# Finer width classes for the experts of a top-2-of-8 mixture

### What is the reference?

```python
logits = (xt @ router).astype(jnp.float32)
top_v, top_i = lax.top_k(logits, TOP_K)                  # 2 of 8
probs = jax.nn.softmax(top_v, axis=-1)
combine = jnp.einsum('nk,nke->ne', probs, jax.nn.one_hot(top_i, N_EXPERTS))
for e in range(N_EXPERTS):
    out = out + combine[:, e:e + 1] * _swiglu(xt, w_gate[e], w_up[e], w_down[e])
# _swiglu: (silu(h @ w_gate) * (h @ w_up)) @ w_down, hidden width 1,408
```

### What does the change do?

The step is 16 tokens in place of 32, and the list of widths in steps is another one. In tokens, the widths before were 128, 160, 192, 224, 256, 320, 384, 448, 512, 576 and 640. After, they are 128, 144, 160, 176, 192, 208, 224, 256, 320, 384, 448, 512, 576 and 640: fourteen bodies in place of eleven. The scratch table `over`, from which the steps are counted, has 8 x 39 entries in place of 8 x 19 and lies in another scratch buffer.

```diff
-        STEP = P // 4
+        STEP = P // 8
...
             NS = T // STEP
-            over = area[:, 400:400 + NE * (NS - 1)].rearrange("p (n b) -> p n b", n=NE)
+            over = tmp[:, 0, 0:NE * (NS - 1)].rearrange("p (n b) -> p n b", n=NE)
...
-            WIDTHS = (4, 5, 6, 7, 8, 10, 12, 14, 16, 18, 20)
+            WIDTHS = (8, 9, 10, 11, 12, 13, 14, 16, 20, 24, 28, 32, 36, 40)
             assert WIDTHS[0] == P // STEP and WIDTHS[-1] == T // STEP
```

### What does the profiler show before the change?

How to read it: one execution, slowest core, us unless ns; L and a number is a source line. 1 busy time by engine, 2 the same in 40 slices (tenths; PEclk the granted TensorE clock), 3 DMA queues, 4 the chain that set the end, 5 groups by cost and what they waited for, 6 DMA issues and landing times. The chain is left out here.

```text
span 2739.6 us, 47944 instructions
## 1 busy us (share of the span) xinstructions
PE 2422.4 (88%) x20469; PEld 1983.8 (72%) x20470; DVE 945.8 (35%) x1681; ACT 715.1 (26%) x1157; POOL 284.0 (10%) x453
## 2 busy tenths in 40 slices
PE   6999678979799999979996789875999999999992
PEld 4555468878799999945554688774987444999992
DVE  1634236653522222227232456432121000222225
ACT  1142242232421122131512522333121000222224
POOL 3300001211300000100000012013011000111102
PEclk8999989989999999989998999897999999999996
DMA  6122140022323223121122300213664221877773
GB/s 225 52 57 62 59 155 7 3 63 93 95 77 90 62 70 97 57 77 54 54 62 82 124 6 3 71 54 129 208 204 135 77 94 59 289 263 274 231 247 120
DMA packets 209592, 290.46 MB, mean 106 GB/s; under 512 B 22179, under 2 KB 159733, under 8 KB 209396
## 3 DMA queue, kind: packets, MB, share of 16 engines
q1 hardware_dynamic: 191635, 264.90, 29.9%
q0 software_dynamic: 15456, 22.10, 2.4%
q10 hardware_dynamic: 2304, 0.53, 0.1%
HBM read 289.55 MB, written 29.36 MB: 116 GB/s over the span
## 5 line engine op out<-in xcount | busy, mean ns | idle before, releaser
L2637 PE MATMUL psum<-h_after,ring 128*128 128x128 f32 (+3 forms) x2816 | 480.1, 334 | 11.6 <-ACT h_after L2704 6.0
L2637 PEld LDWEIGHTS psum<-h_after,ring 128*128 128x128 f32 x2816 | 394.3, 194 | 97.5 <-issue 96.4
L2653 PE MATMUL psum<-u_closing,ring 128*128 128x128 f32 (+3 forms) x1408 | 236.6, 331 | 0.0
L769 PE MATMUL psum<-h_after,ring 128*128 128x512 f32 (+1 forms) x832 | 228.9, 438 | 7.7 <-PEq L656 7.7
L769 PE MATMUL psum<-h_first,ring 128*128 128x512 f32 (+1 forms) x832 | 229.5, 438 | 5.0 <-PEq L542 5.0
L2653 PEld LDWEIGHTS psum<-u_closing,ring 128*128 128x128 f32 x1408 | 193.6, 191 | 42.1 <-issue 41.8
L2785 DVE TENSOR_TENSOR u_closing<-work_closing,psum 128x640 f32<-128x640 f32 x88 | 72.3, 821 | 403.7 <-PE psum L2637 398.3
L769 PEld LDWEIGHTS psum<-h_after,ring 128*128 128x128 f32 x832 | 127.3, 193 | 108.9 <-issue 108.4
L769 PEld LDWEIGHTS psum<-h_first,ring 128*128 128x128 f32 x832 | 127.4, 193 | 106.8 <-issue 106.3
L1990 PE MATMUL psum<-ffn_trunk_high,ffn_weights_high 128*128 128x320 f32 x704 | 162.4, 312 | 9.9 <-DVE ffn_trunk_low L2423 9.8
L2711 ACT ACTIVATE work_closing<-psum 128x640 f32<-128x640 f32 x88 | 61.9, 704 | 381.6 <-PE psum L2637 381.6
(11 more groups left out here) (571 smaller groups left out, 3629.9 us busy)
## 6 DMA issues: line engine op xcount, KB each, us to landing
ring<-in_w_ada_dram SPq DMA_DIRECT2D x96, 512.0 KB, 4.5
ring<-in_moe_w_gate_dram SPq DMA_DIRECT2D x88, 512.0 KB, 4.3
ring<-in_moe_w_up_dram SPq DMA_DIRECT2D x88, 512.0 KB, 4.3
ring<-in_moe_w_down_dram SPq DMA_DIRECT2D x64, 704.0 KB, 5.5
ring<-in_w_in_dram SPq DMA_DIRECT2D x52, 512.0 KB, 3.7
ring<-in_ffn_w_gate_dram SPq DMA_DIRECT2D x22, 512.0 KB, 3.8
ring<-in_ffn_w_up_dram SPq DMA_DIRECT2D x22, 512.0 KB, 3.7
ring<-in_ffn_w_down_dram SPq DMA_DIRECT2D x16, 704.0 KB, 4.5
```

Source lines behind the costliest of these rows:

```text
L769: ins = nc.tensor.matmul(psum[0:m, n % 4, c0:c1], w[:, k, :], h[:, k, c0:c1], start=(k == 0), stop=(k == KD - 1))
L2637: ins = nc.tensor.matmul(psum[:, i % 4, c0:c1], w[:, k, :], h[:, k, c0:c1], start=(k == 0), stop=(k == KD - 1))
L2653: ins = nc.tensor.matmul(psum[:, m % 4, c0:c1], w[:, k, :], hidden[k][:, c0:c1], start=(k == 0), stop=(k == FT - 1))
```

### How long did it take before?

| what | before |
|---|---|
| time, median of 3 runs | 2731.36 us (2722.75 to 2739.3) |
| the profiled execution: time, span | 2741.31 us, 2739.6 us |
| TensorE busy (matmuls) | 2422.4 us, 88% of the span |
| VectorE, ScalarE, GpSimd busy | 945.8, 715.1, 284.0 us |
| matmuls of gate and up (L2637) | 480.1 us busy |
| matmuls of down (L2653) | 236.6 us busy |
| mean granted TensorE clock | 0.941 |

### What happened to the run time?

About level: a run takes 0.32% more time than it did.

The change made the kernel slower by a little: 2740.59 us median of 20 runs (2730.0 to 2749.4) against 2729.49 us of the kernel before on the same chips (20 runs, 2720.81 to 2746.66). The ratio is 1.0032, with a 95% interval from 1.0016 to 1.0048: 4 to 13 us more, where 6 us less had been forecast.

A forecast was written before the change was run, and what follows sets the result against it. TensorE was taken to bound the mixture of experts, working without a gap inside each expert while everything else waits. A 7.0 us gain less 1 us of costs gave 2731.36 - 6 = 2725.4 us, range 2716 to 2736 us.

The forecast's parts named there:

- one expert of eight drops one step: In the mixture of experts, the second expert, with 163 tokens, goes from 192 to 176 columns; the other seven keep their widths.
- this is worth 7.0 us: In an expert's matmuls, 16 fewer columns save 2.35 us in down and 4.7 us in gate and up.
- the longer chain of tests costs nothing: Ahead of each expert, a width test costs next to nothing: gaps were 5.61 us after three tests, 5.12 after nine.
- I take off 1 us for both: Allowance of 1 us against the gain, for longer chains of width tests and the finer count of steps on VectorE.
- the finer count: Counting steps on VectorE is a larger comparison where other engines end later; it shares a 1 us allowance with the tests.
- The rival named in the prediction: At expert transitions, 160's code falls far behind the tests: 5 us more for two or three, about 2737 us; no separate chance.

### Why was the prediction wrong?

The forecast was 2725.4 us, 6 us less; the kernel became slower by 4 to 13 us.

**That one expert of eight drops one step: right.** The counts had been read from the packets of the indirect stores as 182, 163 and at least 145 tokens. After the change the trace shows widths of 192, 176 and 160 for these three, and the others unchanged at 128 and 512.

**That this is worth 7.0 us: right.** The price of 16 columns was taken as half the step between widths 192 and 160, and the second expert's gate, up and down went from 86.2 to 79.2 us. In a second trace, where the granted clock was lower at its start, they took 81.2.

**That the longer chain of tests costs nothing: right for expert seven, and here the sum still went wrong.** With its three tests kept and only its body's code put back to second place, the gap before expert seven was 2.07 us. The step that failed was "I take off 1 us for both": it priced the tests and the finer count, and the place of the bodies' code, which the three new bodies shift, had no term in the sum. The 1 us was read from gaps before experts two and three, 5.61 us after three tests and 5.12 after nine. Both gaps were already the long kind, so they said nothing of an expert that still had the short kind. Expert seven, at width 160, had 1.9 us in the kernel before; its row was in the same timeline. The three new bodies were laid in the order of their widths, so 144 came between 128 and 160, and the gap before expert seven became 5.5 us. In place of 1 us, the two sets of runs show some 13 to 18 us lost (6 and 11 us slower by the medians, and the 7 us gained on top), of which this place in the code accounts for about 6 by the traces.

**The main cause of the outcome is the place of the bodies' code in TensorE's program.** With the same widths, tests and count, and only the order of the code changed so that the bodies which run come first, the kernel took 2724.18 us, 0.9969 (0.9952 to 0.9986) of the kernel before; in the order of the change the ratio was 1.0032 and, in a second set of runs, 1.0021. Three more results agree. With 160 alone put back to second place the kernel took 2735.59 us on a chip where the changed one took 2740.1. With three bodies added to the kernel before that no expert ever chooses, the ratio was 1.0023 (1.0003 to 1.0044). With the code of 160 and of the unused 224 exchanged in the kernel before, it was 1.0026 (1.001 to 1.0042).

**How the displaced code costs time.** In a second trace of the changed kernel, with 160 third, TensorE took 10.87 us from the last matmul of expert six's down projection to the first of expert seven's gate and up, in place of 6.46 with 160 second; behind that the granted clock was 0.75 over 10 us and gate and up took 50.41 in place of 48.05 us. Together 6.8 us, against the 7.0 gained. Over all traces the cost of the two parts was 59.4 to 61.5 us with 160 third or fourth and 54.5 to 56.9 with it second. The wait is there each time. The slower matmuls are not: the first trace of the changed kernel had 48.05 us behind its long gap, and the kernel before had 49.70 behind its short one. Expert one, whose body at 192 moved from third to fifth, took 101.2 to 102.0 us in the four kernels with the bodies in that place and 98.2 and 100.1 in the two with it third and the rest as before: some 2 us more.

The instruction queue, q8, shows the fetches. In each of the 17 gaps of 4.8 us or more between two experts, over all eight traces, at least one of its packets starts inside the gap; of the shorter ones the gap of 2.57 us has one too, and those of 1.2 to 2.1 us have none. At the start of expert seven, first in the second trace of the changed kernel (2525 to 2537 us), then with 160 second (2512 to 2524 us); columns are packets, megabytes and share:

```profile
q8 instruction: 2, 0.03, 1.0%
```

```profile
q8 instruction: 1, 0.02, 0.5%
```

And between experts one and two, in the kernel before (1961 to 2008 us, gap of 5.61 us) and with 160 and 224 exchanged (1957 to 2003 us, gap of 1.20 us):

```profile
q8 instruction: 5, 0.08, 0.8%
```

```profile
q8 instruction: 1, 0.02, 0.3%
```

Of the two packets at expert seven in the changed kernel, one came at 2528.8 us, inside the gap of 2526.6 to 2531.6; the one packet with 160 second came at 2519.8 us, after the transposes had begun at 2519.62. In the last fence the single packet came at 1959 us, long before the branch. So the long gaps are those in which TensorE's next code had still to be brought in. The Trainium skill states in "Runtime: NRT & Kernel Launch", section "Instruction fetch mechanics", that code comes in blocks of 16 KiB, that the prefetch is sequential, and: "A taken branch whose target isn't in the current 2-page window forces a DMA fetch of the target page before execution can continue". The trace agrees with the stall and with the size of the blocks (0.08 MB in 5 packets), but not with a window of two blocks: in the kernel before, four packets came while expert four, the first at 128 columns, ran (2338 to 2381 us), and none from there to the end of expert six, which ran the same body. The same section gives TensorE's instruction memory as 2,048 instructions. That fits better, if a record stands for an instruction: a body at 128 columns leaves some 1,100 records of matmuls and weight loads.

**The rival named in the prediction came true.** It said that the 160 body falls among the far ones and that the time is then about 2737 us. The range ended just below that, at 2736 us, for want of the row that would have raised it: the 1.9 us before expert seven. Its mechanism was right, its number partly luck. It had 5 us for each of two or three transitions; what grew was one gap, by 3.6 us, with a break of 1.1 us in expert one, and the rest of the loss goes with a lower granted clock (0.9402 against 0.9437 over the second set of runs), which it left out.

**What stays open.** Taken over the traces, the mixture of the changed kernel (783.3 and 788.6 us) is on average only 1.5 us longer than that of the kernel before and of the one with the finer count alone (783.6 and 785.4), while the runs say 4 to 13 us in one set and 1 to 10 in the other. One trace of each kernel can't close that: in traces with the same code ahead of the mixture, the mixture began anywhere from 1886.6 to 1898.9 us. The runs put the rest to the clock, 0.0035 lower on average, and not to a line. With 160 alone put back, the kernel was level with the one before (0.9997, 0.998 to 1.0015), though expert two had become 7 us shorter; expert one's 2 us are part of what is missing, and the rest has no cause shown. A small cost of the finer count, 1.001 with an interval that holds 1, isn't excluded either, though its trace shows none on the way to the first expert: 27.33 us from the start of the last matmuls of `route`, as in the kernel before. And what exactly makes a body near was not found: the place of 192 was the same in two kernels that had 5.61 and 1.20 us before expert two. How the bodies fall on the 16 KiB blocks, and the hint that each body gives of its closing branch (`branch_hint`), were not varied by themselves.

### What carries over to other kernels?

When an engine branches between unrolled bodies, a new body can cost the others: look in the timeline at the gap ahead of each body, tell those that end on a semaphore from those that end on "issue", and check which body would lose the short kind. Lay out the bodies that run most first, in the order in which they follow each other, whatever the order of the tests. In this kernel that was worth 14 to 17 us between the two orders, with the same widths and tests. And look at what the granted clock does behind a gap on TensorE: in one trace gate and up took 2.4 us longer behind such a gap, in another of the same kernel no longer at all.

### What did the runs show of the hardware?

A body that ran last can stay loaded. In the kernel before, between 2400 and 2530 us, TensorE ran most of experts five and six at 128 columns, with a branch back between them, and the queues moved no packet of q8; the only instruction packet was one of q14:

```profile
DMA packets 11304, 35.55 MB, mean 273 GB/s; under 512 B 3397, under 2 KB 3397, under 8 KB 11303
q14 instruction: 1, 0.01, 0.0%
```

It isn't always so. At 192 columns after 192, five packets of q8 moved between 1961 and 2008 us in the kernel before, and with the code of 160 and 224 exchanged only one, ahead of the branch.

Code that is never executed has a price: the three unreached bodies made the kernel slower by 0.23% (0.03 to 0.44%). And the order of code alone moved the time by more than the change meant to: from 1.0021 and 1.0032 to 0.9969 of the kernel before.
